# Token groups 1 and 2 loaded later, the first columns ordered by group, w2's first half loaded later

### What is the reference?

```python
def adaln(cvec, w, b):
    m = jax.nn.silu(cvec) @ w + b
    return m.reshape(cvec.shape[0], N_MOD, D_MODEL)

def swiglu(h, w1, w3, w2):
    return (jax.nn.silu(h @ w1) * (h @ w3)) @ w2

def layer(x, mods, l, p, ctx):
    m = [mods[:, j][:, None, :] for j in range(N_MOD)]
    g = p['g_norm'][l]
    hh = rmsnorm(x, g[0]) * (1 + m[1]) + m[0]
    x = x + 0.5 * m[2] * swiglu(hh, p['ffn1_w1'][l], p['ffn1_w3'][l], p['ffn1_w2'][l])
    hh = rmsnorm(x, g[1]) * (1 + m[4]) + m[3]
    y, ctx_out = token_mixer(hh, p, l, ctx)
    ...
```

### Which lines change?

SyncE asks for group 1 when the first pair of weight pieces has landed (it was the third adaLN block), and for group 2 when group 1 has landed (it was at once after group 1). The head's twelve pairs go through all four columns of group 0, then of group 1, then of group 2. Squares 0 and 1 of groups 1 and 2 stay on ScalarE, 2 and 3 go to VectorE, with a semaphore of their own. Norm 1 is taken ahead of pair 3, norm 2 ahead of pair 5. In the loads, w2's first half ("w0") moves from behind a5 to behind a7, a6 goes ahead of g2, a8 and a9 ahead of g3, and a14 ahead of g5.

```diff
--- before.py
+++ after.py
@@ -35,7 +35,7 @@
 CG0 = (0, 4, 8, 11, 15, 19)
 
 
-F1HEAD = [(0, 0), (1, 0), (0, 1), (1, 1), (2, 0), (2, 1), (3, 0), (3, 1), (0, 2), (1, 2), (2, 2), (3, 2)]
+F1HEAD = [(j, g) for g in range(3) for j in range(4)]
 
 
 def backwards(core):
@@ -248,7 +248,7 @@
 
         "ad_in", "ad_si", "ada", "mod", "ad_mm", "ad_ev", "ad_tr", "ad_md", "ad_z",
 
-        "nsq", "nss", "nrt", "nrx", "hh",
+        "nsq", "nsv", "nss", "nrt", "nrx", "hh",
 
         "h1", "h3", "sil", "mul", "o", "res",
 
@@ -588,7 +588,9 @@
     for g in range(3):
         if g == 1:
 
-            Y.wait_ge(S.aw0[2], 16)
+            Y.wait_ge(S.wp[0], 32)
+        if g == 2:
+            Y.wait_ge(S.xld[1], 32)
         for x, o, n in xpieces(T, g, False):
             Y.dma_start(out=x[:].rearrange("p k n -> p (k n)"), in_=I["xT"][:, c0:c0 + KC * n]).then_inc(S.xld[g], 16)
             c0 += KC * n
@@ -690,8 +692,8 @@
         G.dma_start(out=T.w2[:, q * 2816:(q + 1) * 2816], in_=I["f1w2"][hf, q]).then_inc(S.w2[q], 16)
 
 
-F1LOADS = ("g0", "a4", "g1", "a5", "w0", "g2", "a6", "a7", "a8", "g3", "a9", "a10", "a11", "g4", "w1", "a12", "a13",
-           "g5", "a14", "a15", "a16", "a17")
+F1LOADS = ("g0", "a4", "g1", "a5", "a6", "g2", "a7", "w0", "a8", "a9", "g3", "a10", "a11", "g4", "w1", "a12", "a13",
+           "a14", "g5", "a15", "a16", "a17")
 
 
 def pool_ffn1_loads(k):
@@ -866,7 +868,10 @@
         E.wait_ge(S.ad_md, 14)
     for i in range(4):
         sqv = T.sqb[i][:].rearrange("p (c n) -> p c n", c=2)
-        E.wait_ge(S.nsq, 4 * j + i + 1)
+        if j in (1, 2) and i >= 2:
+            E.wait_ge(S.nsv, 2 * (j - 1) + i - 1)
+        else:
+            E.wait_ge(S.nsq, 4 * j + i + 1 - (0, 0, 2)[j] if j < 3 else 4 * j + i - 3)
         E.matmul(ps[:, 0:n], T.onesb[:], sqv[:, 0, 0:n], start=(i == 0), stop=False)
         E.matmul(ps[:, 0:n], T.onesb[:], sqv[:, 1, 0:n], start=False, stop=(i == 3)).then_inc(S.nss, 1)
 
@@ -875,7 +880,9 @@
 
     T, S, E = k.T, k.S, k.nc.tensor
     for i, (j, g) in enumerate(F1HEAD):
-        if i == 2:
+        if i == 3:
+            pe_norm(k, 1, 512)
+        if i == 5:
             pe_norm(k, 2, 512)
         E.wait_ge(S.hh, g + 1)
         if g == 0:
@@ -883,9 +890,6 @@
         if i >= 3:
             E.wait_ge(S.mul, i - 2)
         for w in range(2):
-            if i == 0 and w == 1:
-
-                pe_norm(k, 1, 512)
             wj = T.ring[RING[("ffn1", 0, w)][0]][:, j * 1024:(j + 1) * 1024].rearrange("p (kc n) -> p kc n", kc=KC)
             for kc in range(KC):
                 inst = E.matmul(T.ps[2 * (i % 3) + w][:, 0:512], wj[:, kc, :], T.hh[:, g, kc, :], start=(kc == 0), stop=(kc == KC - 1))
@@ -1454,10 +1458,10 @@
 
 
 
-def act_norm_squares(k, j, g, own, res=None):
+def act_norm_squares(k, j, g, own, res=None, parts=range(4)):
 
     T, S, A = k.T, k.S, k.nc.scalar
-    for i in range(4):
+    for i in parts:
         sqv = T.sqb[i][:].rearrange("p (c n) -> p c n", c=2)
         if j:
             A.wait_ge(S.nss, 4 * (j - 1) + i + 1)
@@ -1505,12 +1509,13 @@
 
 
 def act_ffn1(k):
-    act_silu(k, 0, 512)
-    k.nc.scalar.wait_ge(k.S.xld[2], 16)
-    act_norm_squares(k, 2, 2, False)
-    act_silu(k, 1, 512)
-    act_norm_root(k, 2, 512)
-    for i in range(2, 12):
+    for g in range(1, 3):
+        act_silu(k, 2 * g - 2, 512)
+        act_silu(k, 2 * g - 1, 512)
+        k.nc.scalar.wait_ge(k.S.xld[g], (32, 16)[g - 1])
+        act_norm_squares(k, g, g, False, None, (0, 1))
+        act_norm_root(k, g, 512)
+    for i in range(4, 12):
         act_silu(k, i, 512)
     act_ada(k, 4)
     for fc in range(4, 22):
@@ -1755,7 +1760,6 @@
     A.activation(out=T.silu_c[:], in_=T.craw[:], func=AF.Silu).then_inc(S.ad_si, 1)
     A.wait_ge(S.vconst, 3)
     act_norm_in(k, 0)
-    act_norm_in(k, 1)
     act_ffn1(k)
     for g in range(3):
         A.wait_ge(S.res, 24 + 8 * (g + 1))
@@ -1769,6 +1773,18 @@
 
 
 
+
+
+def dve_norm_squares(k, g):
+
+    T, S, V = k.T, k.S, k.nc.vector
+    V.wait_ge(S.xld[g], (32, 16)[g - 1])
+    for i in (2, 3):
+        sqv = T.sqb[i][:].rearrange("p (c n) -> p c n", c=2)
+        V.wait_ge(S.nss, 4 * (g - 1) + i + 1)
+        for x, o, w in xpieces(T, g, False):
+            inst = V.tensor_tensor(sqv[:, :, o:o + w], x[:, 2 * i:2 * i + 2, :], x[:, 2 * i:2 * i + 2, :], ALU.mult)
+        inst.then_inc(S.nsv, 1)
 
 
 def dve_norm_scale(k, j, g, own):
@@ -1859,8 +1875,14 @@
     out = 0
     for i, (f, g) in enumerate(F1HEAD):
         dve_gated(k, i, g3[:, f, g * 512:(g + 1) * 512], 512)
-        if i in (2, 3):
-            dve_norm_half(k, i - 2)
+        if i == 1:
+            dve_norm_squares(k, 1)
+            dve_norm_scale(k, 1, 1, False)
+            dve_norm_mod(k, 1, 1, 512, 0)
+        if i == 3:
+            dve_norm_squares(k, 2)
+        if i in (3, 4):
+            dve_norm_half(k, i - 3)
     for hf in range(2):
         for f in range(11):
             fc = 11 * hf + f
@@ -2301,8 +2323,6 @@
     dve_mod_vector(k, 1)
     V.wait_ge(S.mod, 2)
     dve_norm_mod(k, 0, 0, 512, 0)
-    dve_norm_scale(k, 1, 1, False)
-    dve_norm_mod(k, 1, 1, 512, 0)
     dve_ffn1(k)
     dve_mixer(k)
```

### What does the profiler show before the change?

How to read it: one execution, slowest core, us unless ns; L and a number is a source line. 1 busy time by engine, 2 the same in 40 slices (tenths; PEclk the granted TensorE clock), 3 DMA queues, 4 the chain that set the end, 5 groups by cost and what they waited for, 6 DMA issues and landing times.

```text
span 1183.7 us, 19664 instructions; the slowest of 8 cores (1173.5 to 1183.7 us)
## 1 busy us (share of the span) xinstructions
PE 1059.1 (89%) x6830; PEld 590.1 (50%) x6830; DVE 458.4 (39%) x991; ACT 385.7 (33%) x832; POOL 89.0 (8%) x167
## 2 busy tenths in 40 slices
PE   1299899999999989899998688888869999999998
PEld 0144344444444435555665445555534458565655
DVE  0361112322212376634455465655553236322211
ACT  2242120012121244435444466666663123311100
POOL 3000000000000001011001111111001000000000
PEclk9599899999999999999999899999968999999999
DMA  9999668342944302423143371100077606988011
GB/s 167 233 156 167 111 104 146 52 76 44 159 68 87 67 18 41 68 54 81 55 99 72 92 125 34 40 11 28 10 121 120 125 1 105 162 151 162 11 54 54
DMA packets 31313, 104.43 MB, mean 88 GB/s; under 512 B 7988, under 2 KB 17332, under 8 KB 22900
## 3 DMA queue, kind: packets, MB, share of 16 engines
q0 software_dynamic: 16784, 81.60, 41.3%
q1 hardware_dynamic: 14436, 21.59, 5.6%
HBM read 173.22 MB, written 11.55 MB: 156 GB/s over the span
## 4 chain that ended last, share of the span: by engine, by line
PE 75%; DMA 9%; ACT 6%; issue 4%; DVE 4%; POOL 1%; ACTq 0%; another core or an unknown queue 0%; DVEq 0%; POOLq 0%
PE ps L911 13%; PE ps L992 10%; PE ps L1031 8%; PE ps L1110 8%; PE ps L1412 7%; PE ps L1099 5%; PE ps L1051 5%; DMA arena<-w_ada 4%; DMA wring<-f1w 4%; PE ps L1094 4%; PE ps L891 4%; PE ps L1348 3%; ACT arena L1714 3%; PE ps L1322 2%; PE ps L1426 2%
## 5 line engine op out<-in xcount | busy, mean ns | idle before, releaser
L911 PE MATMUL ps<-hh,wring 128*128 128x512 bf16 x864 | 192.0, 383 | 0.0
L1843 DVE TENSOR_TENSOR arena<-arena,ps 128x512 bf16<-128x512 f32 (+1 forms) x110 | 69.5, 634 | 274.2 <-PE ps L911 171.4
L1504 ACT ACTIVATE arena<-ps 128x512 f32<-128x512 f32 (+1 forms) x110 | 60.9, 554 | 307.4 <-PE ps L911 197.0
L1110 PE MATMUL ps<-hh,wring 128*128 128x512 bf16 (+1 forms) x704 | 137.0, 343 | 7.0 <-DVE arena L2013 2.2
L911 PEld LDWEIGHTS ps<-hh,wring 128*128 128x128 bf16 x864 | 84.1, 99 | 105.7 <-issue 9.3
L1031 PE MATMUL ps<-hh,wring 128*128 128x512 bf16 (+1 forms) x704 | 115.0, 326 | 1.2 <-DVE arena L1843 0.9
L992 PE MATMUL ps<-arena 128*128 128x512 bf16 x528 | 114.8, 379 | 0.0
L1110 PEld LDWEIGHTS ps<-hh,wring 128*128 128x128 bf16 x704 | 65.4, 98 | 64.0 <-issue 16.4
L1031 PEld LDWEIGHTS ps<-hh,wring 128*128 128x128 bf16 x704 | 68.7, 98 | 46.9 <-issue 2.1
L992 PEld LDWEIGHTS ps<-arena 128*128 128x128 bf16 x528 | 51.6, 98 | 62.0 <-issue 0.4
L1099 PE MATMUL ps<-wring,hh 128*128 128x256 bf16 x576 | 73.9, 286 | 0.2 <-issue 0.2
(11 more groups left out here) (244 smaller groups left out, 1265.6 us busy)
## 6 DMA issues: line engine op xcount, KB each, us to landing
arena<-w_ada POOLq DMA_DIRECT2D x18, 1024.0 KB, 19.0
wring<-w_ml POOLq DMA_DIRECT2D x14, 1024.0 KB, 9.1
wring<-f2w POOLq DMA_DIRECT2D x8, 1024.0 KB, 16.6
wring<-f1w POOLq DMA_DIRECT2D x6, 1024.0 KB, 15.6
arena<-w_mg POOLq DMA_DIRECT2D x6, 1024.0 KB, 25.9
arena<-f1w POOLq DMA_DIRECT2D x8, 704.0 KB, 48.3
arena<-f2w POOLq DMA_DIRECT2D x4, 1408.0 KB, 20.4
nC<-stage SPq DMA_DIRECT2D x16, 256.0 KB, 2.2
```

Of the source, the lines that this page charges most:

```text
L911: inst = E.matmul(ps[:, 0:n], wv[:, kc, j * 128:(j + 1) * 128], T.hh[:, g, kc, 0:n], start=(kc == 0), stop=(kc == KC - 1))
L1110: inst = E.matmul(ps[:, 0:w], wv[:, kc, c0:c0 + 128], hv(T, kc, t0, w), start=(kc == 0), stop=(kc == KC - 1))
L1843: V.tensor_tensor(dst, T.sil[idx % 2][:, 0:n], T.ps[2 * (idx % 3) + 1][:, 0:n], ALU.mult).then_inc(S.mul, 1)
```

### What were the times without the change?

| what | value |
|---|---|
| time, median of 3 runs | 1186.9 us (1183.94 to 1188.93) |
| profiled execution | 1185.11 us, span of its slowest core 1183.7 us |
| spans of the cores | 1173.5 to 1183.7 us |
| TensorE matmul busy | 1059.1 us, 89% |
| DMA engines' mean busy share, 0 to 51 us | 0.95 |
| the same, 60 to 102 us | 1.02 |
| the same, 102 to 135 us | 0.94 |
| the same, 200 to 300 us | 0.38 |
| TensorE in the head, waits for weights (wring<-f1w) until 110 us | 11.8 us in 2 waits, the longest 9.5 |
| group 1's first half (x<-xT, 1024 KB), issue to landing | 10.3 us |
| group 1's second half (arena<-xT, 1024 KB), issue to landing | 15.2 us |
| group 2 (arena<-xT, 2048 KB), issue to landing | 22.6 us |

### What did the forecast say?

Until about 130 us the kernel was taken to live from its loads. 7.2 us (block 6) plus 0 to 2 (head), less about 1 (restarts), made 7 us: 1186.9 to 1180 us, range 1173 to 1188.

### Did it help?

The kernel needs nearly the same time, 0.37% more.

The changed kernel takes 1189.51 us (median), the kernel before in the same comparison 1185.38 us: ratio 1.0037, 95% interval 1.0026 to 1.0049, about 4 us slower. Executions in which the cores of one die were slowed at a lower granted clock are left out of every ratio here; that leaves a single execution, and so no ratio, for the kernel with late tokens alone, and its profile is read on a core of the other die. The profiled execution's slowest core spans 1187.3 us (before 1183.7), the eight cores 1178.1 to 1187.3 us.

A forecast was written before the change was run, and what follows sets the result against it.

The forecast's parts named there:

- The earlier start: Head: without the token loads beside them, the first weights land near 43 us; the first column starts at 45, about 6 earlier.
- Group 1 ready near 69, head ending near 100: Head: group 1 lands at 53 to 57 us, is modulated near 69; the twelve head products end near 100, before 102.01.
- the head's term: Head: of the roughly 6 us earlier start little stays; the head's products end 0 to 2 us sooner.
- Restarts at a low clock: Head: TensorE restarting at a low clock takes about 1 us off the gain.
- adaLN block 6 ahead of w2: After the head: block 6 lands near 110 us, needed at 125; gives back 4.8 wait plus 2.4 low clock, 7.2 us.
- The rival: Head: weight pieces three, four and group 1 late together; TensorE stands still 12 us more, low clock after, 1192; slower 0.09.

### Why was the prediction wrong?

**Main cause of the measured outcome.** The kernel got slower because group 1's tokens are asked for later and land at 59.7 us instead of 49.5. The chain behind the landing (squares, sums, root, scaling, modulation) takes about 15 us in both kernels, so group 1 is ready at 75.0 us instead of 64.9 (slowest cores). TensorE starts on group 0 six microseconds earlier but has run out of it at 69.5 us. The head's idle time grows from 2.3 to 12.0 us, and its granted clock falls from 0.94 to 0.86 (the two levels behind such a mean are 1.2 and 2.4 GHz). The head, the first four columns, ends at 107.9 us instead of 100.2 (medians of the cores), and this uses up what the new order of the loads gives: with that order alone the ratio was 0.9942, with the whole change 1.0037. A part of that distance arises only in the mixer and stays open (below).

Runs show that late tokens do this without the rest of the change: with the two token waits alone put into the kernel before, TensorE stood still for 11.51 and 8.16 us at the norms, and the one execution that can be compared took 1193.29 us against about 1182. They also show a second fault, hidden behind the first. With the tokens asked for early again in the changed kernel the ratio was 1.0091, not better. The change also moved norm 1's work to later places: the squares behind the SiLU and the gating of the head's second pair, the sums behind the third. So the squares began at 61.83 us, some 12 us after the landing, and the sums at 67.47. Working by groups with the norms' work in its old places and the new order of the loads gave 0.9934, against 1.0082 with the new places, early tokens and all squares on ScalarE. Sharing the squares with VectorE changed nothing (1.0091 against 1.0082).

**The earlier start: right.** TensorE was to start at 45 us; it started at 44.90. With the token loads held back the first weights landed at 42.4 us. The Trainium skill ("DMA: Bandwidth & Descriptors", section "Issuing engines are not separate DMA queues") says that transfers issued from different engines run on the same 16 DMA engines and interleave; the trace agrees: between 43 and 51 us in the kernel before, while loads of both queues were under way, packets of both moved and the DMA share stood at 1.04.

**Group 1 ready near 69, head ending near 100: the step that failed.** The prediction let group 1 land at 53 to 57 us, 10 to 14 us after it was asked for, and be ready 12 to 16 us later. The page before already had 15.2 us for its second half. It landed at 59.7: asked for at 42.8, it needed 16.85 us beside other loads. The chain up to the first product took 15.6 us more, inside what was allowed: squares 2.5, sums on TensorE to 64.9 (waiting for them had brought the granted clock down, each product took 0.43 us apart instead of 0.22), a table load of 1.28 us with Ln and Exp to 67.7, scaling and modulation to 75.0. The Trainium skill ("ScalarE: Activation LUTs", section "What ACT_TABLE_LOAD costs") states about 1283 ns for the table load itself and about 1380 ns of drain with it, 2.66 us for a switch; the trace agrees with 1.28 us for the load and shows no drain, as Ln starts at 66.24 us, right behind the load of 64.95. Group 2 was ready at 94.8 instead of 81.1 us, and its scaling and modulation in VectorE's order held up gatings that TensorE waited for, 0.82 and 1.51 us. So the head's term, put at a gain of 0 to 2 us, was a loss of 7.7, the low clock included.

**Restarts at a low clock: mis-sized.** About 1 us was allowed; the same head products cost 4.8 us more of busy time. Behind the stop of 5.80 us the next 16 products took 6.30 us instead of the 3.6 that they take at full clock. The Trainium skill ("TensorE: Matmul & The Clock Gate", section "Part 1: The HAM clock gate") tells of two clock levels set by how busy the engine was; the granted clock in these rows, 0.66 between 60 and 70 us and 1.00 between 90 and 110, agrees.

**adaLN block 6 ahead of w2: right in size, but counted as a separate gain.** The forecast was 7.2 us. With only the order of the loads changed the kernel gained 0.58% (ratio 0.9942), about 7 us, and the stretch from the head's end to w2 shrank from 88.2 to 81.1 us (medians). In the changed kernel it takes 81.1 too. But with the change made and only the order of the loads left as it was, it took 82.3: a head that ends 7.5 us later gives the queue the time it lacked, so 5.8 of these microseconds come back whatever the order. The term could be added to the head's only as long as the head ended in time.

**The rival was the better forecast, and half right in its mechanism.** It let weight pieces and group 1 come late together and hold TensorE for 12 us more in the head, ending at 1192, and slower got 0.09. Measured were 9.8 us more of idle time and 4.8 of clock. But only group 1 was late: no core waited longer than 1.71 us for weight pieces.

**What stays open.** Where the products with w2 start, the median core is about 1.2 us behind the kernel before (189.0 against 187.7) and the slowest is not behind (191.4 against 191.7), yet the slowest core's span is 3.6 us longer. So the late head and the gain of the loads nearly cancel, and in these executions most of what the changed kernel is slower by arises behind them. Two cores of the changed kernel (4 and 5) take 996.0 and 995.2 us from there to the end, the six others 990.5 to 991.6; the kernel before takes 987.9 to 992.3. The difference arises in the mixer, where no line was changed. Between 745 and 760 us core 4 had a granted clock of 0.77 and core 3 of 1.00. One core of the kernel by groups with the norms' work in its old places shows the same (994.7 us against 987.9 to 991.3), so it isn't tied to the changed head; one or two cores of each of three further kernels with a late head do so too (994.4 to 995.7 us). Why it strikes some cores, here the slowest, was not settled, and neither was whether the change makes it more frequent.

### What carries over to other kernels?

When a first tile is made to start earlier by holding back the loads of the second, follow the second tile's whole chain (landing, squares, sum, root, scaling) up to its first product, and compare its end with the moment at which the first tile's work runs out; here 6 us gained at the start became 7.7 lost at the end of the head. Work that another engine's chain waits for, such as a norm's squares and sums, belongs ahead of bulk work whose own inputs may be late, and that in the order of every engine that takes part. Do not add a gain in waits for loads to a change of the work before them: work that ends later makes such waits vanish on its own, so take the two terms one at a time.

### What did the runs show of the hardware?

The token loads did not come quicker when they were asked for later: group 1's second half took 15.2 us from issue to landing when asked for at 34 us and 16.85 us when asked for at 43 us, with the DMA engines fully busy in both cases (share 1.04 and 1.05 between 43 and 51 us). Afterwards the loads had nothing to do, because GpSimd's queue stood at block 6, whose buffer comes free only with the row product at the head's end (it waited 100.7 us for that product). GpSimd's timeline and the windows of the changed kernel, core 4 (same columns as above):

```profile
111.24 0.53 POOL L683 DMA_DIRECT2D arena<-w_ada  x1 [100.69 <-PE pst L942]
```

```profile
80.00:90.00 10.00, 9.95 (x45) 4.35 (x44) 3.56 (x7) 4.97 (x6) 0.00 (x0) 0.96 0.88 145
90.00:100.00 10.00, 7.61 (x35) 3.28 (x35) 7.09 (x13) 1.79 (x3) 0.00 (x0) 1.00 0.05 10
100.00:110.00 10.00, 9.95 (x47) 4.41 (x45) 1.96 (x3) 1.79 (x3) 0.00 (x0) 1.00 0.01 2
```

The DMA share was 0.05 and 0.01 for 20 us, and neither this nor w2's later landing cost TensorE anything: in the stretch after the head it waited for no load.
